# The inner activations of the feed-forward networks, moved in the core's memory so that their addresses agree with the weights' by 2048

### What is the reference?

```
# block 1, each layer l: D_FF = 2816
gate, up = jnp.split(rmsnorm(x, g_ffn_pre[l]) @ w_ffn_in[l], 2, axis=-1)
f = (jax.nn.silu(gate) * up) @ w_ffn_out[l]
x = x + rmsnorm(f, g_ffn_post[l])

# block 2, each layer l: D_FF_2 = 4096
x = x + jnp.square(jax.nn.relu(h @ w1)) @ w2        # h = rms_norm(x, g)
```

### What was edited?

Two unused buffers are put ahead of the inner activations: 352 values (1408 bytes) in block 1 and 368 values (1472 bytes) in block 2. And the bytes kept at the bottom for dynamic DMAs go from 16384 to 8192, by which every buffer of the kernel moves down by 8192.

```diff
@@ class Tensors, __init__
                 attention(space, "cross", 3, MEM)
             with ExitStack() as space:
                 most = max(n for _, n in FF_HALVES)
+                sb(space, "aside", [P, 352])
                 self.h_hi1 = sb(space, "h_hi", [P, most, S], F32R)
                 self.h_lo1 = sb(space, "h_lo", [P, most, S], F32R)
         with ExitStack() as space:
             most = max(n for _, n in FF2_HALVES)
+            sb(space, "aside", [P, 368])
             self.h_hi2 = sb(space, "h_hi", [P, most, S], F32R)
             self.h_lo2 = sb(space, "h_lo", [P, most, S], F32R)
@@ kernel
-    nc = bacc.Bacc("TRN2", target_bir_lowering=False, num_devices=1)
+    nc = bacc.Bacc("TRN2", target_bir_lowering=False, num_devices=1, dynamic_dma_scratch_size=8192)
```

### What does the profiler show before the change?

One profiled execution on the slowest core, in us unless ns is written; L12 is line 12 of the kernel. 1 busy time (PEld: TensorE's weight loads), 2 busy tenths in 40 slices (PEclk: granted clock), 3 DMA queues, 4 the chain that ended last, 5 costly groups with the idle time before them and its releaser, 6 DMA issues.

```text
span 3224.1 us, 35390 instructions
## 1 busy us (share of the span) xinstructions
PE 3016.8 (94%) x14000; PEld 2446.1 (76%) x14000; DVE 1642.7 (51%) x2781; ACT 1251.2 (39%) x2072; POOL 128.2 (4%) x116
## 2 busy tenths in 40 slices
PE   7988998999989899989999898999999987999999
PEld 6766777788866778777888676778888865788887
DVE  6663555434456554554334576554434457554342
ACT  4565434323235554343222444434423323343141
POOL 1001000000010000000000100000000012000000
PEclk8998999999988999999999898999999987999999
DMA  3112311332221123113332122321232222123222
GB/s 124 39 33 86 108 56 53 105 98 92 97 68 39 37 73 112 59 52 99 98 97 93 65 95 77 104 79 47 91 102 94 98 98 85 40 86 101 95 96 81
DMA packets 78357, 261.99 MB, mean 81 GB/s; under 512 B 8944, under 2 KB 15472, under 8 KB 77552
## 3 DMA queue, kind: packets, MB, share of 16 engines
q1 hardware_dynamic: 77472, 258.25, 24.6%
q10 hardware_dynamic: 720, 1.48, 0.1%
HBM read 257.59 MB, written 2.10 MB: 81 GB/s over the span
## 4 chain that ended last, share of the span: by engine, by line
PE 79%; DVE 12%; ACT 5%; issue 2%; DMA 1%; POOL 0%; DVEq 0%; ACTq 0%; SPq 0%; POOLq 0%
PE bank L1038 21%; PE bank L1041 21%; PE bank L1039 21%; PE bank L1153 3%; PE bank L1169 3%; DVE w_lo L1510 2%; DVE xT L1549 2%; PE bank L1160 2%; PE bank L1033 2%; PE bank L1035 2%; PE bank L1034 2%; PE bank L1076 2%; DVE in_lo L1538 1%; PE bank L1062 1%; DVE wide L1546 1%
## 5 line engine op out<-in xcount | busy, mean ns | idle before, releaser
L1510 DVE TENSOR_TENSOR w_lo<-stage,w_hi 128x1024 fp32r<-128x1024 f32 (+3 forms) x480 | 579.5, 1214 | 976.6 <-ACT w_hi L1196 974.9
L1038 PE MATMUL bank<-in_hi,w_hi 128*128 128x512 f32 (+1 forms) x2400 | 945.9, 394 | 28.4 <-DVE w_lo L1510 11.0
L1041 PE MATMUL bank<-in_lo,w_hi 128*128 128x512 f32 (+1 forms) x2400 | 932.1, 388 | 20.5 <-DVE in_lo L1538 13.8
L1039 PE MATMUL bank<-in_hi,w_lo 128*128 128x512 f32 (+1 forms) x2400 | 929.0, 387 | 0.0
L1196 ACT ACTIVATE w_hi<-stage 128x1024 fp32r<-128x1024 f32 (+3 forms) x480 | 492.7, 1034 | 1008.3 <-PE bank L1041 940.9
L1038 PEld LDWEIGHTS bank<-in_hi,w_hi 128*128 128x128 f32 x2400 | 463.3, 193 | 127.7 <-issue 22.1
L1041 PEld LDWEIGHTS bank<-in_lo,w_hi 128*128 128x128 f32 x2400 | 461.1, 192 | 120.6 <-DVE in_lo L1538 23.3
L1039 PEld LDWEIGHTS bank<-in_hi,w_lo 128*128 128x128 f32 x2400 | 463.1, 193 | 92.2 <-issue 4.7
L1038 PE MATMUL bank<-h_hi,w_hi 128*128 128x512 f32 x864 | 340.8, 394 | 0.0
L1041 PE MATMUL bank<-h_lo,w_hi 128*128 128x512 f32 x864 | 339.8, 393 | 0.0
L1039 PE MATMUL bank<-h_hi,w_lo 128*128 128x512 f32 x864 | 337.7, 391 | 0.0
(11 more groups left out here) (261 smaller groups left out, 3095.8 us busy)
## 6 DMA issues: line engine op xcount, KB each, us to landing
stage<-weights_dram SPq DMA_DIRECT2D x446, 512.0 KB, 3.5
mem_stage<-memT_dram SPq DMA_DIRECT2D x48, 128.0 KB, 2.7
stage<-weights_dram SPq DMA_DIRECT2D x16, 256.0 KB, 2.5
stage<-weights_dram SPq DMA_DIRECT2D x10, 384.0 KB, 3.0
stage<-weights_dram SPq DMA_DIRECT2D x8, 416.0 KB, 3.1
xT<-xT_dram SPq DMA_DIRECT2D x4, 512.0 KB, 7.5
v_mem<-memT_dram SPq DMA_DIRECT2D x2, 1024.0 KB, 4.9
outT_dram<-xT SPq DMA_DIRECT2D x2, 1024.0 KB, 5.1
```

The source lines that it names most:

```text
L1038: pe.engine.matmul(out, hi[:, j, cols], src_hi[:, p.src0 + c, 0:p.width], start=first, stop=False)
L1039: pe.engine.matmul(out, lo[:, j, cols], src_hi[:, p.src0 + c, 0:p.width], start=False, stop=False)
L1041: mm = pe.engine.matmul(out, hi[:, j, cols], src_lo[:, p.src0 + c, 0:p.width], start=False, stop=last)
L1510: dve.engine.tensor_tensor(t.w_lo[:, r, 0:n], t.stage[:, s, 0:n], t.w_hi[:, r, 0:n].bitcast(F32), ALU.subtract).then_inc(dve.up(sig.w_lo, ...
```

### How fast was the old version?

| | |
|---|---|
| runs | 3234.42 us median (3230.95 to 3241.73) |
| profiled execution, whole time | 3225.42 us |
| its span, first to last instruction | 3224.1 us |
| TensorE busy with matmuls | 3016.8 us, 94% of the span, 14000 instructions |
| TensorE weight loads | 2446.1 us, beside the matmuls |
| VectorE | 1642.7 us, 51% |
| ScalarE | 1251.2 us, 39% |
| GpSimd | 128.2 us, 4% |
| DMA | 261.99 MB, mean 81 GB/s |

### What did the forecast say?

The prediction took TensorE's own matmul pace to bound the kernel. Gains of 7.0 us in block 1 and 3.2 us in block 2 sum to 10.2 us, taking 3234.42 to 3224.2 us, with a range from 3218 to 3235.

### Did it help?

Change in run time: -0.45%.

The changed kernel takes 3222.14 us (median of 9 runs, 3216.47 to 3229.48), the kernel before 3237.71 us in the same comparison (median of 9, 3228.79 to 3243.04). The ratio is 0.9955 with a 95% interval of 0.994 to 0.997: faster, by 0.3 to 0.6%. The stages that the change touches account for 10.5 us, a ratio of 0.9968, which lies in both intervals.

The account below looks back on a forecast made before the run.

Parts of the forecast that it names:

- What bounds the kernel: Whole kernel: TensorE, busy for 94% of the span, sets the length of the feed-forward stages by its own pace.
- The cause: Feed-forward matmuls: pace goes with the address remainder, not stage, height or operand role; 226.7 ns at differences 0 or 256.
- Block 1: Its four stages with `h`: 59.85 us in place of 61.60, a gain of 1.75 us each, 7.0 us together.
- Block 2: Its four stages with `h`: 87.10 us in place of 87.90, a gain of 0.80 us each, 3.2 us together.
- third rival: Stages with `h`: the common remainder doesn't settle, block 1 gains 2.0 us, block 2 loses 3.8, time 3236.2; chance 0.03.
- Edits costed at nothing: Weight supply, writing `h` at its new address, and moving all buffers by 8192 were each taken to cost nothing.
- The time: Whole kernel: 3234.42 us less 10.2 gives 3224.2 us, a change of 0.32%.
- the stretches at the low clock: Parts at 1.2 GHz, 290 us: shifts taken as zero, widening the range by 3 us.
- The bound that nothing is slower than 233.3 ns: Stages with `h`: at this slowest pace block 2 would lose 6.8 us while block 1 stayed.
- fourth rival: Matmuls with `in_hi`: moving buffers by 8192 costs 14.6 us at 228.9 ns or 43.7 at 233.3; chance 0.04, 0.03 slower.
- What would show it: Stages with `h` at 59.8 to 59.9 and 87.0 to 87.1 us; `in_hi` stages, gates and block 2's `mem_hi` unchanged.
- The rule weighed in the prediction: TensorE's memory reads: two independent ports, so the place of `h` could not matter, gain 0; no-change chance 0.05.

Follow-up runs that it names:

- e3: Kernel before with the two blocks' remainders of `h` exchanged (block 1 at 704, block 2 at 768), single execution: 228.9 ns a matmul in block 1, 233.3 in block 2.
- e4: Kernel before with 128 (block 1) and 192 (block 2) unused bytes ahead of `h`, region unchanged, so `h` equals the weights modulo 256 only: ratio 0.9975.
- e6: Kernel before with smaller region and `h` 192 (block 1) and 160 (block 2) above the weights modulo 256, single execution: 233.3 and 234.3 ns a matmul.
- e7: Kernel before with smaller region and `h` 224 (block 1) and 192 (block 2) above the weights modulo 256, single execution: 233.3 ns a matmul at 192.
- e9: Kernel before with the smaller region and 640 unused bytes ahead of `w_hi`, moving the weights and all behind them: ratio 1.0088, 28.5 us slower.
- e12: Changed kernel with 128 unused bytes ahead of `xT`, every buffer 128 bytes higher, differences unchanged, single execution: place had no part; no separate time is given.
- e1: Kernel before with only the smaller region at the bottom, every buffer 8192 bytes lower: ratio 1.000 (0.9985 to 1.0014).
- e11: The changed kernel once more, unchanged, against the kernel before: 3222.76 us against 3235.72, ratio 0.9963 (0.9951 to 0.9975).
- e8: Kernel before with one of `h_hi` and `h_lo` equal to the weights modulo 256, the other 128 above, swapped between blocks, single execution: 228.9 ns in both.
- e10: Kernel before with the smaller region and unused buffers putting all larger buffers at 128 modulo 256: ratio 0.9966 (0.995 to 0.9981).

### Why was the prediction right, by its own steps?

*What bounds the kernel.* Right: TensorE's pace alone. No stage with `h` got idle time or another clock, and each has its whole gain.

*The cause.* Right: the remainder. The comparison that carried it was of `mem_hi` in two blocks and of `xc_hi`, and it held against the stronger test of e3. It was said there that a difference of 256 does no harm; e4 made of it that 256 suffices. One reading in this step was wrong: that the role of the operand has no part. `mem_hi` of block 2 and `xc_hi` have the same remainder, 704, and yet go at 233.3 ns as the stationary operand and at 228.9 as the moving one. What counts is the moving address minus the stationary one: with the weights moving over `mem_hi` it is 192 modulo 256, and `h` at 192 above the weights goes at 233.3 too (e6, e7). Nor is it the remainder by itself, but the difference (e9, e12). The forecast took both to 0, where neither slip shows.

*Block 1.* 59.85 us forecast, 59.84 measured. *Block 2.* 87.10 forecast, 87.04 measured, so 0.87 us a stage and not 0.80. The forecast took its pace from a stage with `in_hi` that followed on a stage with unequal `h`, and the first ten or so of it were still slow, 231.7 ns on average by their starts in the trace; that stage too went from 87.09 to 87.04. That `h` would not settle, the third rival, fell with both blocks. With 4 x 1.75 and 4 x 0.87 the stages with `h` gain 10.5 us where 10.2 were forecast.

*Edits costed at nothing.* Right in all three: supply (102 GB/s where 99 were, and no idle time), writing `h` at the new address (`in_hi`'s stages at 119.68), and the region (e1).

*The time.* 3224.2 us forecast, 3222.1 measured. The forecast was 0.32% of gain, and the comparisons give 0.45% (0.3 to 0.6) and 0.37% (0.25 to 0.49). That the two times are only 2.1 us apart is in part luck. The kernel before stood at 3237.71 us in this comparison and not at 3234.42, so the medians differ by 15.6 us, where the prediction allowed 8 to 12 and put any more down to the stretches at the low clock; in e11 they differ by 13.0. That these stretches made the excess isn't shown. The stages give 10.5 us.

*What was mis-sized.* The bound that nothing is slower than 233.3 ns: a difference of 160 gives 234.3 (e6). The fourth rival's price of 43.7 us for `in_hi` at the slow pace: e9, which brings just that about by another way, costs 28.5 us (23 to 34), as the slow pace was 232.4 and not quite all of the 38 us that this makes was seen. Neither was on the forecast's own path.

*What would show it.* The gates did stay at their pace. Their rows in the changed kernel, the first and the tenth, are 2.06 us apart, 228.9 ns each, as in the earlier trace rows:

```profile
1877.90 0.39 PE L1055 MATMUL bank<-xc_hi,w_hi 128*128 128x512 f32 x1
...
1879.96 0.39 PE L1055 MATMUL bank<-xc_hi,w_hi 128*128 128x512 f32 x1
```

`mem_hi` of block 2 stayed too. The first and the tenth are 2.10 us apart, 233.3 ns each, as in the earlier trace rows:

```profile
2719.24 0.39 PE L1035 MATMUL bank<-w_hi,mem_hi 128*128 128x512 f32 x1
...
2721.34 0.40 PE L1035 MATMUL bank<-w_hi,mem_hi 128*128 128x512 f32 x1
```

*The rule weighed in the prediction.* The Trainium skill's page "SBUF — State Buffer", section "Who interferes with whom", makes TensorE's two read ports independent. By that the stages of e3 could not have changed places; the measurement decides. That two reads of the memory collide, the stream of the moving operand and the load of the next stationary one, would fit e8 and e9, but no run here shows the collision itself. Shown is the pace by address, and no more.

### What carries over to other kernels?

When two stages issue the same matmul on equal tiles and at the same clock, divide each stage's length by its count. If the quotients differ, look at the addresses of the moving and the stationary operand modulo 256, since no view of the profile names this cause. For fp32r matmuls of 512 columns, each with its own weight load, buffers equal modulo 256 were quickest here at the full clock, worth up to 3% of such a stage, at the cost of an unused buffer of under 256 bytes. For 256 columns they were not, and for the fp32 matmuls of this kernel nothing changed (e10), so it has to be tried for each shape. A change of 0.3% is read from stages at the full clock and from many runs, not from two spans.

### What did the hardware show that I had not expected?

- The price of unequal addresses is neither proportional to the difference nor symmetric: 233.3 ns at 32, 228.9 at 64, and again 233 to 234 from 96 to 224.
- At 1.2 GHz 512 columns take 427 ns, so that twice the clock would give 213.3; at 2.4 GHz they take 226.7 even at equal addresses. The Trainium skill's page "TensorE: Matmul & The Clock Gate", section "Back-to-back issue gap", has N / 2.4 + 2.5 ns for an isolated matmul, an estimate of 216 ns for 512 columns. The same section has about 131 ns at 512 columns for a stream of weight loads and matmuls. This kernel's trios are such a stream and reach neither at any address tried; the measurement decides.
- At a difference of 128 the operands' absolute place is worth another 0.9 ns (e9); at 64 (e9) and at 0 (e12) it is worth nothing.
- At the low clock unequal addresses cost nothing: 427 ns for 512 columns in e9 as at equal addresses.
- With 256 columns a difference of 64 is quicker than equal addresses, 117.7 against 120.0 ns (e10).
